# Second layer's state-space set-up, spread piece by piece over the first layer's MLP

## The chip, the cores and the metric

The kernel runs on the 8 cores of one Trainium2 chip. All cores run the same program on their own tokens and exchange nothing. The metric is the device time of the slowest core in microseconds, as the median of the runs shown. The engines are named as the profile names them: PE (TensorE), DVE (VectorE), ACT (ScalarE), POOL (GpSimd), SP (SyncE, which here only issues DMAs).

## What is computed

Two layers with shared weights are applied to context and latent tokens; each core holds 1536 tokens of width 1024. Cut to what matters here:

```python
def layer(x, mod, p, lam_init, ctx, angs):
    h = rmsnorm(x, p['norm1_g']) * (1.0 + sc1) + sh1
    mix, st = token_mixers(h, p, lam_init, ctx, angs)   # three attentions and a state-space mixer
    x = x + g1 * mix
    h = rmsnorm(x, p['norm2_g']) * (1.0 + sc2) + sh2
    x = x + g2 * sq_relu_mlp(h, p)                      # relu(h @ w1) ** 2 @ w2
    return x, st

def ssm_scan(u, a_re, a_im, log_dt, b_re, b_im, c_re, c_im, h0):
    dt = jnp.exp(log_dt)[:, None]
    a_bar = jnp.exp(lax.complex(a_re, a_im) * dt)
    b_bar = ((a_bar - 1.0) / lam)[..., None] * lax.complex(b_re, b_im)
    ...
```

The state-space mixer of the kernel works with tables: powers of `a_bar`, sines and cosines, and small matrices made from `b_bar`, `c` and those powers. They depend on the weights alone. Making them is called the set-up, or the build, below. The first layer's is made at the very start; the second layer's is made beside the first layer's MLP. Their results go through DRAM (`tab_dr`, `prm_dr`) and are read back in the second layer's attention part.

## The kernel before

**The MLP (L1793 to L1834).** It goes through 4 quarters `q` of the hidden width. Each quarter has 24 tiles of the first product (3 groups of 512 tokens `g`, 8 tiles `j`) and 24 tiles of the second (`g`, 8 tiles `f`). This makes 192 tiles, and the text calls the place of each a slot: slot 48q + 8g + j for a first-product tile, 48q + 24 + 8g + f for a second-product tile. A tile is 8 matmuls of 128x128 by 128x512 in bf16.
- First product: PE (L1800) writes a PSUM bank, ACT takes the relu (L1810) into one of four buffers `rl`, DVE squares it (L1816) into `aT`.
- Second product: PE (L1824) writes a bank from `aT`, DVE adds it to the residual `Xt` (L1833). ACT has no work there.
- The PSUM banks 0 to 6 go round (`next_bank`), so PE can start a tile only when the tile seven before it has been taken from its bank. ACT needs the square of four tiles before for its buffer. Bank 7 is kept for the row sums of the norms (L608) and for the set-up.

Each engine works through its own list in order, and waits on semaphores.

**The set-up.** `BUILD` is the list of its steps: ld, dt, adt, arg, mag, red, sin, pow, cf, gin, then for j = 0 to 3: prod, tr 0, tr 1, mm 0, mm 1, out; last zero. What each step is:
- ld, out (SP, `sp_build`): loads, and stores of the finished matrices. SP has no MLP work and simply waits for them in order. The step sin has stores of tables too (L704, L705).
- dt, mag, sin (ACT, L719 to L733): exponentials and sines; sin loads another function table and loads the first one back.
- adt, arg, red, pow, cf, gin (DVE): the arguments, their reduction to one period (red, 12 operations, L781 to L790), powers, coefficients.
- prod j (DVE, L747 and L885): 12 products and sums of 128x512 f32, the last one with the key `("p5", j, 1)`. POOL has a prod j of its own (L959 to L968).
- tr j, r: PE (L914) transposes four blocks of the products, ACT copies the bank (L738). The first one waits for `("p5", j, 1)`.
- mm j, b: PE (L927, L929) makes 16 small f32 matmuls into bank 7; DVE masks and adds them (key `mt` for the first operation, L902 for the last).
- gin and zero (POOL): three memsets (L948 to L950) at gin; one of 128x12288 (L974) and 16 small DMAs (L977) at zero.

**Where the steps stand.** Before the change `build_steps` gives step n of the list to slot 26 + 4n, on every engine alike, after that engine's tile of the slot. So prod 0 stands at slot 66, tr (0, 0) at slot 70, mm (0, 1) at 82 and prod 1 at 90. The whole step of an engine is issued at once:

```python
                    for f in range(8):
                        dve_w2_tile(l, q, g, f)
                        for st in build_steps(l, q * 48 + 24 + g * 8 + f):
                            dve_build(1, st)
```

POOL walks through the same slots without tiles; it issues the weight DMAs (`pool_chunk`, L1847 and L1849) at slots 24 and 48 of each quarter's turn. The first layer's own set-up, at the start of the kernel, uses the same functions without slots.

Of the kernel before, what the change touches and what calls it, by code (L numbers as in the profile page):

```python
# [359 lines left out]
def _emit(book):  # L360
# [380 lines left out]
    def dve_build(l, st):  # L741
        def chain(ins, key):
            ins.then_inc(*v_sb.mark((l, key)))
            return (v_sb, (l, key))
# [13 lines left out]
        elif st == "arg":  # L758
# [5 lines left out]
            for a in range(3):  # L764
                tt(("mg", a), mg[:, a], cf(0).unsqueeze(2).to_broadcast([128, 16, 8]), e[:, a], MUL)
                tt(("an", a), an[:, 0, a], cf(1).unsqueeze(2).to_broadcast([128, 16, 8]), e[:, a], MUL)
            tt("tb", b_tab[:, 0], cf(2).unsqueeze(2).to_broadcast([128, 16, 129]),
               b_k.unsqueeze(1).to_broadcast([128, 16, 129]), MUL)
            for w in sDVE.new((v_sb, (l, "tb"))):
                dve.wait_ge(*w)  # L770
            chain(dve.tensor_scalar(b_ang[:, 384:768], b_ang[:, 0:384], math.pi / 2, None, op0=ADD), "an1")
            chain(dve.tensor_scalar(b_tab[:, 1].rearrange("p q k -> p (q k)"), b_tab[:, 0].rearrange("p q k -> p (q k)"),
                                    math.pi / 2, None, op0=ADD), "arg")
        elif st == "red":
            for i, t in enumerate((b_ang, b_tab[:, 0].rearrange("p q k -> p (q k)"),
                                   b_tab[:, 1].rearrange("p q k -> p (q k)"))):
# [10 lines left out]
                k = tt(("k2", i), t, t, m, ADD)  # L787
                for w in sDVE.new(k):
                    dve.wait_ge(*w)
                chain(dve.tensor_scalar(t, t, 3.1415925, -3.1415925, op0=MIN, op1=MAX), ("k3", i) if i < 2 else "red")  # L790
        elif st == "pow":
# [3 lines left out]
            tt("pw1", fl(1), b_ang[:, 0:384], b_mag, MUL)  # L795
            tt("pw0", fl(0), b_ang[:, 384:768], b_mag, MUL)
        elif st == "cf":
# [38 lines left out]
            t4 = b_tmp[:, 768:1024].rearrange("p (q c) -> p q c", q=16)  # L836
            tt("b0", t1, cr, b_B[:, 0], MUL)
            tt("b1", t2, ci, b_B[:, 1], MUL)
            tt("b2", t3, cr, b_B[:, 1], MUL)
            k = tt("b3", t4, ci, b_B[:, 0], MUL)  # L840
            for w in sDVE.new(k):
                dve.wait_ge(*w)
            tt("Bb0", b_Bb[:, 0], t1, t2, SUB)
            tt("Bb1", b_Bb[:, 1], t3, t4, ADD)
        elif st == "gin":
# [7 lines left out]
            for d, kk in ((0, 1), (1, 128)):  # L853
                tt(("g0", d), tq[:, 0, d], cs[:, :, d, kk], hv[:, :, d, 0], MUL)
                tt(("g1", d), tq[:, 1, d], sn[:, :, d, kk], hv[:, :, d, 1], MUL)
                tt(("g2", d), tq[:, 2, d], cs[:, :, d, kk], hv[:, :, d, 1], MUL)
                k = tt(("g3", d), tq[:, 3, d], sn[:, :, d, kk], hv[:, :, d, 0], MUL)
                for w in sDVE.new(k):
                    dve.wait_ge(*w)
                tt(("g4", d), gv[:, :, d, 0], tq[:, 0, d], tq[:, 1, d], SUB)  # L860
                tt(("g5", d), gv[:, :, d, 1], tq[:, 2, d], tq[:, 3, d], ADD)
            chain(dve.tensor_copy(h0b[:, :, :], h0[:, :, :]), "gin")
        elif st[0] == "prod":
# [5 lines left out]
            for i, (a, t, sg) in enumerate(((0, b_Bb, 1), (1, b_C, -1))):  # L869
                re, im = b_prod[2 * i], b_prod[2 * i + 1]  # L870
                ka = tt(("p0", j, i), b_ta, pw(0, a, j), bc(t, 0, j), MUL)
                kb = tt(("p1", j, i), b_tb, pw(1, a, j), bc(t, 1, j), MUL)
                for w in sDVE.new(kb):
                    dve.wait_ge(*w)
                k = tt(("p2", j, i), re, b_ta, b_tb, SUB)
                for w in sDVE.new(k):
                    dve.wait_ge(*w)
                tt(("p3", j, i), b_ta, pw(0, a, j), bc(t, 1, j), MUL)
                kb = tt(("p4", j, i), b_tb, pw(1, a, j), bc(t, 0, j), MUL)
                for w in sDVE.new(kb):  # L880
                    dve.wait_ge(*w)
                if sg > 0:
                    k = tt(("p5", j, i), im, b_ta, b_tb, ADD)
                else:
                    k = chain(dve.scalar_tensor_tensor(out=im, in0=b_ta, scalar=-1.0, in1=b_tb, op0=MUL, op1=SUB),  # L885
                              ("p5", j, i))
                for w in sDVE.new(k):
                    dve.wait_ge(*w)
        elif st[0] == "mm":
            j, b = st[1], st[2]  # L890
            for w in sDVE.new((pe_sb, (l, "mm", j, b)), (v_sb, (l, "gin")), *([(d_bout, (l, j - 1, 2))] if j else [])):
                dve.wait_ge(*w)
# [1038 lines left out]
    def scalar_program():  # L1931
# [17 lines left out]
        for l in range(2):  # L1949
# [29 lines left out]
            for q in range(4):  # L1979
                for g in range(3):  # L1980
                    for j in range(8):
                        if q == 0 and g == 0:
                            act_sq("n2", l, 2, j)
                        act_w1_tile(l, q, g, j)
                        for st in build_steps(l, q * 48 + g * 8 + j):
                            act_build(1, st)
                    if q == 0 and g == 0:
                        act_r("n2", l, 2)
                for s in range(24):
                    for st in build_steps(l, q * 48 + 24 + s):  # L1990
                        act_build(1, st)
# [8 lines left out]
    def vector_program():  # L2000
        dve.memset(epsc[:, 0:1], EPS).then_inc(*v_set.mark("eps0"))
# [41 lines left out]
        for l in range(2):  # L2043
# [337 lines left out]
```

## Time and profile before

| what | value |
|---|---|
| median of 3 runs | 2090.46 us (2088.1 to 2097.85) |
| profiled execution, its own time | 2086.96 us |
| its span, slowest core (core 3) | 2085.9 us |
| spans of the 8 cores | 2060.4 to 2085.9 us |
| PE busy | 1611.4 us (77%) |
| DVE busy | 1035.6 us (50%) |
| ACT busy | 906.7 us (43%) |
| POOL busy | 493.8 us (24%) |
| chain that ended last | PE 54%, DVE 14%, DMA 10%, issue 7%, ACT 7% |

The span runs from the first to the last instruction of a core. Busy shares are means over the whole span, so they say nothing about a single stage; the first layer's MLP runs from about 793 to 1198 us and the second's from about 1720 to 2059 us. Of a group of matmuls the profile models the end: a group's length is some 0.16 us more than the distance to the start of the next group behind it. Distances between starts are exact, so the text uses these.

### The profile page before, as it was taken

How to read it: one execution, taken by the hardware profiler on the slowest of the kernel's cores; microseconds unless marked ns; L12 is line 12 of the kernel's file. 1: busy time of each engine (PE TensorE's matmuls, PEld its weight loads, DVE VectorE, ACT ScalarE, POOL GpSimd, SP SyncE). 2: the span in 40 equal slices, each digit the busy share in tenths (PEclk: the TensorE clock that was granted, in tenths of full speed). 3: DMA queues.
4: the chain of work that ended last, by engine and by line, in shares of the span. 5: the costliest groups of instructions: out<-in, count | busy, mean ns of one | idle time of the engine just before them, and what ended most of it. 6: DMA issues, size and time to landing. Idle time of an engine off the chain costs nothing.

```text
span 2085.9 us, 25410 instructions; the slowest of 8 cores (2060.4 to 2085.9 us)
## 1 busy us (share of the span) xinstructions
PE 1611.4 (77%) x7766; PEld 723.2 (35%) x7766; DVE 1035.6 (50%) x1876; ACT 906.7 (43%) x1305; POOL 493.8 (24%) x634
## 2 busy tenths in 40 slices
PE   0043668687659899979999976767788899999995
PEld 0043223233323334434444432323332334444442
DVE  2533646376743346575453556456653355332334
ACT  0100327687667834030202135877787923112023
POOL 2243431066541110022222104046541000000000
PEclk9999988899989999989999989989999999999997
DMA  9755164334454260342225255121131052222302
GB/s 187 164 98 101 38 133 76 91 63 85 92 100 88 67 131 11 56 94 52 66 57 98 84 164 78 52 65 46 60 91 52 1 121 40 42 41 48 60 15 121
DMA packets 90724, 163.14 MB, mean 78 GB/s; under 512 B 35952, under 2 KB 55024, under 8 KB 84320
## 3 DMA queue, kind: packets, MB, share of 16 engines
q0 software_dynamic: 37232, 76.11, 22.7%
q1 hardware_dynamic: 53360, 85.40, 12.5%
q8 instruction: 67, 1.10, 0.2%
q14 instruction: 65, 0.53, 0.1%
HBM read 195.55 MB, written 42.01 MB: 114 GB/s over the span
## 4 chain that ended last, share of the span: by engine, by line
PE 54%; DVE 14%; DMA 10%; issue 7%; ACT 7%; SPq 5%; POOL 2%; DVEq 0%; ACTq 0%; POOLq 0%
PE pp L1824 15%; PE pp L1800 14%; PE pp L1395 5%; PE pp L1416 4%; DVE Qr L747 3%; PE pp L1778 3%; PE pp L1154 3%; DMA Xr<-tab_dr 3%; SPq L1726 2%; DMA prm_dr<-Qr 2%; PE pp L1504 2%; DMA ndgv<-Kr 1%; PE pp L927 1%; DVE Hr L637 1%; DMA h_sb<-h 1%
## 5 line engine op out<-in xcount | busy, mean ns | idle before, releaser
L1429 ACT ACTIVATE Xr<-pp 128x1024 bf16<-128x1024 f32 x416 | 413.9, 1024 | 131.3 <-PE pp L1395 127.5
L1800 PE MATMUL pp<-Hr,Vr 128*128 128x512 bf16 x1536 | 342.6, 383 | 5.4 <-DVE Xr L1833 5.4
L1824 PE MATMUL pp<-Kr,Vr 128*128 128x512 bf16 x1536 | 339.7, 383 | 0.0
L1416 PE MATMUL pp<-Xr,Vr 128*128 128x512 bf16 (+1 forms) x896 | 264.4, 377 | 44.5 <-DVE Xr L1538 44.4
L1395 PE MATMUL pp<-Qr,Kr 128*128 128x512 bf16 (+1 forms) x896 | 260.6, 379 | 43.8 <-ACT Xr L1429 29.1
L1810 ACT ACTIVATE Vr<-pp 128x512 bf16<-128x512 f32 x192 | 113.5, 598 | 358.8 <-PE pp L1800 350.8
L1833 DVE SCALAR_TENSOR_TENSOR Xr<-pp,mod_sb,Xr 128x512 f32<-128x512 f32 x192 | 142.4, 750 | 155.2 <-PE pp L1824 154.0
L1800 PEld LDWEIGHTS pp<-Hr,Vr 128*128 128x128 bf16 x1536 | 151.3, 99 | 189.3 <-issue 14.0
L1824 PEld LDWEIGHTS pp<-Kr,Vr 128*128 128x128 bf16 x1536 | 151.2, 99 | 183.5 <-issue 6.3
L1816 DVE TENSOR_TENSOR Kr<-Vr 128x512 bf16<-128x512 bf16 x192 | 81.9, 440 | 197.6 <-ACT Vr L1810 197.0
L1154 PE MATMUL pp<-Hr,Xr 128*128 128x512 bf16 x480 | 128.5, 420 | 28.9 <-DVE Vr L1117 15.1
L1416 PEld LDWEIGHTS pp<-Xr,Vr 128*128 128x128 bf16 x896 | 88.4, 100 | 156.0 <-issue 76.7
L602 ACT ACTIVATE Nr<-Xr 128x512 bf16<-128x512 f32 x120 | 69.9, 621 | 161.3 <-PE pp L608 153.2
L1395 PEld LDWEIGHTS pp<-Qr,Kr 128*128 128x128 bf16 x896 | 74.6, 100 | 179.5 <-issue 164.5
L747 DVE TENSOR_TENSOR Qr<-Qr 128x512 f32<-128x512 f32 (+6 forms) x166 | 110.1, 700 | 52.0 <-ACT Qr L719 22.4
L738 ACT CAST Qr<-pp 128x512 bf16<-128x512 f32 x16 | 9.4, 586 | 241.9 <-PE pp L914 119.4
L914 PE MATMUL pp<-Qr 128*128 128x128 f32 x64 | 15.4, 388 | 115.1 <-DVE Qr L885 95.7
L631 DVE SCALAR_TENSOR_TENSOR Nr<-Xr,mod_sb,Nr 128x512 f32<-128x512 f32 x96 | 71.1, 751 | 54.7 <-ACT Nr L621 47.2
L1778 PE MATMUL pp<-Hr,Kr 128*128 128x512 bf16 x384 | 85.0, 383 | 0.2 <-DVE Xr L1787 0.2
L1154 PEld LDWEIGHTS pp<-Hr,Xr 128*128 128x128 bf16 x480 | 50.1, 106 | 96.7 <-issue 52.8
L1847 POOL DMA_DIRECT2D Vr<-w x16 | 8.7, 547 | 274.7 <-PE pp L1800 273.4
L608 PE MATMUL pp<-Nr,mats_sb 128*128 128x512 bf16 x120 | 49.4, 433 | 31.2 <-ACT Nr L602 26.9
(196 smaller groups left out, 2052.3 us busy)
## 6 DMA issues: line engine op xcount, KB each, us to landing
Vr<-w POOLq DMA_DIRECT2D x32, 1024.0 KB, 10.6
Vr<-wada POOLq DMA_DIRECT2D x12, 1024.0 KB, 22.6
Xr<-xT SPq DMA_DIRECT2D x6, 2048.0 KB, 25.8
Ur<-wada POOLq DMA_DIRECT2D x48, 256.0 KB, 4.5
Xr<-prm_dr SPq DMA_DIRECT2D x16, 512.0 KB, 3.7
Xr<-tab_dr SPq DMA_DIRECT2D x16, 384.0 KB, 4.5
xpark<-Xr SPq DMA_DIRECT2D x3, 2048.0 KB, 6.3
Xr<-xpark SPq DMA_DIRECT2D x3, 2048.0 KB, 10.1
```

Source lines behind the costliest of these rows:

```text
L631: dve.scalar_tensor_tensor(out=tn[c % 2], in0=Xt[:, g, c, :], scalar=mod[:, l, j0 + 8 + c, cd:cd + 1], in1=rn, op0=MUL, op1=MUL).then_inc( ...
L747: return chain(dve.tensor_tensor(out=out, in0=a, in1=b, op=op), key)
L1154: ins = pe.matmul(bank(b), lhsT=ring[n % RING][:, c, :], rhs=Ht[:, c, g * 512:(g + 1) * 512], start=(c == 0), stop=(c == 7))
L1395: ins = pe.matmul(PP[i % 2][:, at:at + n], lhsT=Kt[:, kt, kc], rhs=Qt[:, g, hs, qc], start=(at % 512 == 0), stop=True, skip_group_check=True)
L1416: ins = pe.matmul(bank(obank(u, e))[:, qc], lhsT=V4[:, vt, h["v"], 64 * e:64 * e + 128], rhs=pT[i % 3][:, at:at + n], start=(k == 0 and j ...
L1429: act.activation(out=pT[i % 3], in_=PP[i % 2][:, :], func=AF.Exp, scale=UNITS[u][1]["sc"]).then_inc(*a_ex.mark((l, i)))
L1778: ins = pe.matmul(bank(b), lhsT=wo[f][:, c, :], rhs=Ht[:, c, g * 512:(g + 1) * 512], start=(c == 0), stop=(c == 7))
L1800: ins = pe.matmul(bank(b), lhsT=W1V[n % 4][:, c, m0:m0 + 128], rhs=Ht[:, c, g * 512:(g + 1) * 512], start=(c == 0), stop=(c == 7))
L1810: act.activation(out=rl[n % 4], in_=bank(PBANK["w1", l, q, g, j]), func=AF.Relu).then_inc(*a_rl.mark((l, q, g, j)))
L1816: dve.tensor_tensor(out=aT[:, j, g * 512:(g + 1) * 512], in0=rl[n % 4], in1=rl[n % 4], op=MUL).then_inc(*v_w1.mark((l, q, g, j)))
L1824: ins = pe.matmul(bank(b), lhsT=W2V[2 + j // 4][:, j % 4, f * 128:(f + 1) * 128], rhs=aT[:, j, g * 512:(g + 1) * 512], start=(j == 0), sto ...
L1833: dve.scalar_tensor_tensor(out=Xt[:, g, f, :], in0=bank(PBANK["w2", l, q, g, f]), scalar=mod[:, l, 40 + f, cd:cd + 1], in1=Xt[:, g, f, :], ...
```

## The change

A table of slots takes the place of the fixed distance of 4, the steps of DVE become generators that stop (`yield`) after each small piece, and DVE and ACT take a step one slot later than PE and POOL. Cut to its core (the `yield` lines not shown stand in adt to gin in the same manner):

```diff
     def dve_build(l, st):
+        for _ in dve_pieces(l, st):
+            pass
+
+    def dve_pieces(l, st):
+
         def chain(ins, key):
...
                 k = chain(dve.tensor_scalar(m, t, 1.0 / TWO_PI, MAGIC, op0=MUL, op1=ADD), ("k0", i))
+                yield
...
             for i, (a, t, sg) in enumerate(((0, b_Bb, 1), (1, b_C, -1))):
                 re, im = b_prod[2 * i], b_prod[2 * i + 1]
                 ka = tt(("p0", j, i), b_ta, pw(0, a, j), bc(t, 0, j), MUL)
+                yield
                 kb = tt(("p1", j, i), b_tb, pw(1, a, j), bc(t, 1, j), MUL)
+                yield
...
                               ("p5", j, i))
+                yield
...
             k = tt(("mt", j, b), b_mt, bank(7).rearrange("p (g d n) -> p g d n", g=2, d=2),
                    b_tri.unsqueeze(1).to_broadcast([128, 2, 2, 128]), MUL)
+            yield
...
+    BUILD_AT = {"dt": 6, "adt": 8, "arg": 9, "mag": 16, "red": 16, "sin": 29, "pow": 36, "cf": 38, "gin": 46, "zero": 146}
+    for j in range(4):
+        BUILD_AT["prod", j] = 52 + 20 * j
+        for n, x in enumerate((("tr", j, 0), ("tr", j, 1), ("mm", j, 0), ("mm", j, 1))):
+            BUILD_AT[x] = 64 + 20 * j + 2 * n
+
     def build_steps(l, slot):
-
-        n = (slot - 26) // 4
-        return [BUILD[n]] if l == 0 and slot >= 26 and (slot - 26) % 4 == 0 and n < len(BUILD) else []
+        return [st for st in BUILD if l == 0 and BUILD_AT.get(st) == slot]
...
-                        for st in build_steps(l, q * 48 + g * 8 + j):
+                        for st in build_steps(l, q * 48 + g * 8 + j - 1):
                             act_build(1, st)
...
     def vector_program():
+        begun = []
+
+        def dve_piece(l, slot):
+
+            begun.extend(dve_pieces(1, st) for st in build_steps(l, slot - 1))
+            while begun:
+                if next(begun[0], "end") != "end":
+                    return
+                begun.pop(0)
...
                         dve_w1_tile(l, q, g, j)
-                        for st in build_steps(l, q * 48 + g * 8 + j):
-                            dve_build(1, st)
+                        dve_piece(l, q * 48 + g * 8 + j)
```

The computation and every instruction stay the same; only the places in the lists of PE, ACT, DVE and POOL change. SP's list is the same.

DVE around the product block of j = 0. `Kr<-Vr` is the square of a first-product tile, `Xr<-pp,mod_sb,Xr` the addition of a second-product tile, `Qr<-Qr 128x512` an operation of the product block, and the first `Qr<-pp,Qr` the operation `mt` of mm (0, 0). Before:

```order
L1816 TENSOR_TENSOR Kr<-Vr 128x512 x4
L747 TENSOR_TENSOR Qr<-Qr 128x512 x11
L885 SCALAR_TENSOR_TENSOR Qr<-Qr 128x512
L1816 TENSOR_TENSOR Kr<-Vr 128x512 x5
L1833 SCALAR_TENSOR_TENSOR Xr<-pp,mod_sb,Xr 128x512 x7
L747 TENSOR_TENSOR Qr<-pp,Qr 128x512
```

Now, the end of the same block:

```order
L752 TENSOR_TENSOR Qr<-Qr 128x512
L1843 TENSOR_TENSOR Kr<-Vr 128x512
L752 TENSOR_TENSOR Qr<-Qr 128x512
L1843 TENSOR_TENSOR Kr<-Vr 128x512
L910 SCALAR_TENSOR_TENSOR Qr<-Qr 128x512
L1843 TENSOR_TENSOR Kr<-Vr 128x512 x5
L752 TENSOR_TENSOR Qr<-pp,Qr 128x512
L1843 TENSOR_TENSOR Kr<-Vr 128x512
L752 TENSOR_TENSOR Qr<-Qr 128x256
```

The 12 operations stood in one block behind the tile of slot 66; now one stands behind the tile of each slot from 53 to 64, and `mt` behind that of slot 69.

PE at the same place. Before (L914 are the transposes tr (0, 0) and tr (0, 1), L927 begins mm (0, 0)):

```order
L1800 MATMUL pp<-Hr,Vr 128x512 x184
L914 MATMUL pp<-Qr 128x128 x4
L1800 MATMUL pp<-Hr,Vr 128x512 x8
L1824 MATMUL pp<-Kr,Vr 128x512 x24
L914 MATMUL pp<-Qr 128x128 x4
L1824 MATMUL pp<-Kr,Vr 128x512 x32
L927 MATMUL pp<-Qr 128x128
```

Now:

```order
L1827 MATMUL pp<-Hr,Vr 128x512 x136
L941 MATMUL pp<-Qr 128x128 x4
L1827 MATMUL pp<-Hr,Vr 128x512 x16
L941 MATMUL pp<-Qr 128x128 x4
L1827 MATMUL pp<-Hr,Vr 128x512 x16
L954 MATMUL pp<-Qr 128x128
```

The first transposes stood behind 23 tiles of the quarter (slot 70), four tiles behind DVE's block; now they stand behind 17 (slot 64), in the slot in which DVE issues the last operation of the block. The steps are 2 tiles apart, where they were 4.

POOL at the step gin. `Vr<-w` are weight chunks: L1847 those of the first product, L1849 those of the second. Before:

```order
L1849 DMA Vr<-w 128x4096 x2
L1847 DMA Vr<-w 128x4096 x2
L1849 DMA Vr<-w 128x4096 x2
L948 MEMSET Qr 128x8x64
L949 MEMSET Qr 64x8x128
L950 MEMSET Qr 64x8x128
```

Now:

```order
L1879 DMA Vr<-w 128x4096 x2
L975 MEMSET Qr 128x8x64
L976 MEMSET Qr 64x8x128
L977 MEMSET Qr 64x8x128
L1881 DMA Vr<-w 128x4096 x2
L986 TENSOR_TENSOR Qr<-Qr 128x512
```

The memsets of gin, which wait for DVE, now stand ahead of the DMA of the second quarter's second-product weights.

## Rows read from the trace of the kernel before

**Rows 1.** Stretches: length, busy (instructions) of PE, PEld, DVE, ACT, POOL; PEclk, DMA, GB/s.

```profile
810.80:1178.16 367.36, 337.62 (x1570) 159.56 (x1568) 193.99 (x334) 67.00 (x109) 78.36 (x74) 0.95 0.30 66
1736.86:2040.76 303.90, 303.90 (x1410) 137.77 (x1409) 111.78 (x192) 55.39 (x93) 6.34 (x12) 1.00 0.22 42
```

**Rows 2.** PE timeline: start us, length us, line, operation, count, [idle before <-releaser].

```profile
810.79 27.79 PE L1800 MATMUL pp<-Hr,Vr 128*128 128x512 bf16 x128
...
895.82 31.16 PE L1800 MATMUL pp<-Hr,Vr 128*128 128x512 bf16 x136 [5.45 <-DVE Xr L1833]
935.56 1.09 PE L914 MATMUL pp<-Qr 128*128 128x128 f32 x4 [8.58 <-DVE Qr L885]
...
945.18 0.60 PE L914 MATMUL pp<-Qr 128*128 128x128 f32 x4
...
952.62 0.48 PE L927 MATMUL pp<-Qr 64*128 64x128 f32 x2
...
954.98 7.08 PE L1824 MATMUL pp<-Kr,Vr 128*128 128x512 bf16 x32
...
989.41 1.09 PE L914 MATMUL pp<-Qr 128*128 128x128 f32 x4 [4.17 <-DVE Qr L885]
990.29 3.62 PE L1824 MATMUL pp<-Kr,Vr 128*128 128x512 bf16 x8
993.70 5.87 PE L1800 MATMUL pp<-Hr,Vr 128*128 128x512 bf16 x24
...
1045.49 1.09 PE L914 MATMUL pp<-Qr 128*128 128x128 f32 x4 [6.02 <-DVE Qr L885]
...
1099.17 1.09 PE L914 MATMUL pp<-Qr 128*128 128x128 f32 x4 [4.34 <-DVE Qr L885]
```

**Rows 3.** Timeline of DVE, same MLP: tile operations, red, and product blocks.

```profile
804.92 1.76 DVE L1816 TENSOR_TENSOR Kr<-Vr 128x512 bf16<-128x512 bf16 x5
...
829.07 0.43 DVE L1816 TENSOR_TENSOR Kr<-Vr 128x512 bf16<-128x512 bf16 x1 [1.30 <-ACT Vr L1810]
...
840.41 0.75 DVE L1833 SCALAR_TENSOR_TENSOR Xr<-pp,mod_sb,Xr 128x512 f32<-128x512 f32 x1 [0.56 <-PE pp L1824]
...
870.29 2.72 DVE L1833 SCALAR_TENSOR_TENSOR Xr<-pp,mod_sb,Xr 128x512 f32<-128x512 f32 x4
...
879.07 0.55 DVE L781 TENSOR_SCALAR Qr<-Qr 128x768 f32<-128x768 f32 x1
...
893.78 1.24 DVE L790 TENSOR_SCALAR Qr<-Qr 128x2064 f32<-128x2064 f32 x1
...
919.20 1.02 DVE L1816 TENSOR_TENSOR Kr<-Vr 128x512 bf16<-128x512 bf16 x1 [1.30 <-ACT Vr L1810]
...
921.34 13.05 DVE L747 TENSOR_TENSOR Qr<-Qr 128x512 f32<-128x512 f32 x11
934.50 0.69 DVE L885 SCALAR_TENSOR_TENSOR Qr<-Qr 128x512 f32<-128x512 f32 x1
```

**Rows 4.** Groups by shape, DVE, 921 to 925 and 1091 to 1094 us.

```profile
L747 DVE TENSOR_TENSOR Qr<-Qr 128x512 f32<-128x512 f32 x3 | 4.8, 1624 | 0.1
...
L747 DVE TENSOR_TENSOR Qr<-Qr 128x512 f32<-128x512 f32 x5 | 4.0, 816 | 0.3
```

**Rows 5.** Timeline of POOL, same MLP: POOL's second block begins and ends.

```profile
971.19 1.06 POOL L959 TENSOR_TENSOR Qr<-Qr 128x512 f32<-128x512 f32 x1 [29.95 <-DMA prm_dr<-Qr]
...
982.13 1.66 POOL L968 TENSOR_SCALAR Qr<-Qr 64x512 bf16<-64x512 f32 x1 [0.16 <-POOL Qr L968]
```

**Rows 6.** Timeline of PE, elsewhere: waits near 2 us and the matmuls behind.

```profile
599.78 0.59 PE L1395 MATMUL pp<-Qr,Kr 128*128 128x512 bf16 x2 [2.06 <-ACT Xr L1429]
...
1462.96 0.59 PE L1416 MATMUL pp<-Xr,Vr 128*128 128x512 bf16 x1 [2.24 <-DVE Xr L1538]
1463.34 1.06 PE L1395 MATMUL pp<-Qr,Kr 128*128 128x512 bf16 x2
```

**Rows 7.** DMA issues of the page: the MLP's weights, KB each, us to landing.

```profile
Vr<-w POOLq DMA_DIRECT2D x32, 1024.0 KB, 10.6
```

More of the change, by code:

```diff
@@ L787, in dve_build @@
                 k = tt(("k2", i), t, t, m, ADD)
+                yield
                 for w in sDVE.new(k):
@@ L790, in dve_build @@
                 chain(dve.tensor_scalar(t, t, 3.1415925, -3.1415925, op0=MIN, op1=MAX), ("k3", i) if i < 2 else "red")
+                yield
         elif st == "pow":
@@ L795, in dve_build @@
             tt("pw1", fl(1), b_ang[:, 0:384], b_mag, MUL)
+            yield
             tt("pw0", fl(0), b_ang[:, 384:768], b_mag, MUL)
@@ L806, in dve_build @@
                 dve.wait_ge(*w)
+            yield
             aRe, aIm = b_sa[:, 0, :], b_sa[:, 1, :]
@@ L816, in dve_build @@
             k = tt("c11", cf(11), aIm, aIm, MUL)
+            yield
             for w in sDVE.new(k):
@@ L824, in dve_build @@
             k = chain(dve.reciprocal(cf(15), cf(14)), "c15")
+            yield
             for w in sDVE.new(k):
@@ L836, in dve_build @@
             t4 = b_tmp[:, 768:1024].rearrange("p (q c) -> p q c", q=16)
+            yield
             tt("b0", t1, cr, b_B[:, 0], MUL)
             tt("b1", t2, ci, b_B[:, 1], MUL)
+            yield
             tt("b2", t3, cr, b_B[:, 1], MUL)
             k = tt("b3", t4, ci, b_B[:, 0], MUL)
+            yield
             for w in sDVE.new(k):
@@ L861, in dve_build @@
                 tt(("g5", d), gv[:, :, d, 1], tq[:, 2, d], tq[:, 3, d], ADD)
+                yield
             chain(dve.tensor_copy(h0b[:, :, :], h0[:, :, :]), "gin")
@@ L871, in dve_build @@
                 ka = tt(("p0", j, i), b_ta, pw(0, a, j), bc(t, 0, j), MUL)
+                yield
                 kb = tt(("p1", j, i), b_tb, pw(1, a, j), bc(t, 1, j), MUL)
+                yield
                 for w in sDVE.new(kb):
@@ L875, in dve_build @@
                 k = tt(("p2", j, i), re, b_ta, b_tb, SUB)
+                yield
                 for w in sDVE.new(k):
@@ L878, in dve_build @@
                 tt(("p3", j, i), b_ta, pw(0, a, j), bc(t, 1, j), MUL)
+                yield
                 kb = tt(("p4", j, i), b_tb, pw(1, a, j), bc(t, 0, j), MUL)
+                yield
                 for w in sDVE.new(kb):
@@ L886, in dve_build @@
                               ("p5", j, i))
+                yield
                 for w in sDVE.new(k):
@@ L894, in dve_build @@
                    b_tri.unsqueeze(1).to_broadcast([128, 2, 2, 128]), MUL)
+            yield
             for w in sDVE.new(k):
@@ L1989, in scalar_program @@
                 for s in range(24):
-                    for st in build_steps(l, q * 48 + 24 + s):
+                    for st in build_steps(l, q * 48 + 24 + s - 1):
                         act_build(1, st)
@@ L2082, in vector_program @@
                         dve_w2_tile(l, q, g, f)
-                        for st in build_steps(l, q * 48 + 24 + g * 8 + f):
-                            dve_build(1, st)
+                        dve_piece(l, q * 48 + 24 + g * 8 + f)
             if l == 0:
+                assert not begun
                 dve_h("n1", 1, 1)
```

## The prediction

> **What bounds the kernel now.** I read four views in this order. The chain that ended last is PE in 54% of its steps and DVE in 14%, so the question for the first layer's MLP is what PE waits for there. The stretch view gives the size at once: 176 slots of the MLP (810.8 to the norm sums at 1178.2 us) take 367.36 us in the first layer and the same 176 slots take 303.90 us in the second, where there is no set-up and PE is busy throughout at a granted clock of 1.00, its higher level of 2.4 GHz [rows 1]. A slot is thus 303.90 / 176 = 1.727 us. The timeline of PE then shows where the other 63.5 us are. The set-up's own work on PE is small: four transposes take 0.60 - 0.16 = 0.44 us at the high clock (at 945.18) and a mm step 2.36 us (952.62 to 954.98), and there are 8 of each: 8 x 0.44 + 8 x 2.36 = 22.4 us [rows 2]. The rest, 63.5 - 22.4 = 41.1 us, is what the set-up costs by its place. It has two parts:
> - Five waits for DVE: 5.45 + 8.58 + 4.17 + 6.02 + 4.34 = 28.6 us [rows 2]. The first is DVE doing the 12 operations of red in one go (879.07 to 895.0, some 16 us), while the addition that would free PE's bank stands behind them; the seven banks are worth 12.1 us. The other four are the transposes waiting for the last operation of a product block: that block takes 13.05 + 0.1 + 0.69 us behind a tile of slot 66, and the transposes follow four slots later, 6.9 us [rows 3].
> - The clock after them. Behind each wait the matmuls run at half rate (1.2 GHz) for a time: after the 4.17 us wait the transposes take 0.88 instead of 0.44, the next tile 3.41 instead of 1.73, the three behind it 5.87 - 0.16 = 5.71 instead of 5.18: 2.65 us. After the first wait it is 31.16 - 0.16 - 17 x 1.727 = 1.6 us [rows 2]. The remainder of the 41.1 us, 12.5 us, is nearly all this.
>
> **The change part by part.** No instruction is added, so the 22.4 us stay, and everything below is about the 41.1 us. T is the moment when PE has done a tile.
>
> Red and the early steps. They stand one piece per slot at slots 9 to 28. Red's pieces are from 0.55 to 2.3 us (a 2064-wide f32 product; the plain ones 1.24) and last 16 us as a block [rows 3]; with twelve tile operations between them, each 0.33 us from start to start for a square ((1.76 - 0.43) / 4) and 0.66 for an addition ((2.72 - 0.75) / 3), 7 x 0.33 + 5 x 0.66 = 5.6 us [rows 3], DVE needs about 21.5 us for slots that PE does in 12 x 1.73 = 20.7. DVE comes to them about 2 us late, since the norm of the third token group has held it. It is then some 3 us behind, against 12.1 us of banks. So the first wait, 5.45 us, goes. The step sin moves to slot 30, a second-product slot, where ACT has no tile to delay. Cost taken: nothing. The cover is the banks; if it were gone the price is the old wait of 5.45 us at most.
>
> The transposes tr (j, 0). DVE issues p5 in slot 64 + 20j, behind its own tile of that slot, and PE's transposes stand directly behind the same tile. So PE must now wait each time, by the length of a chain. In a first-product slot (64 and 104) the square starts 829.07 - (810.79 + 10 x 1.727) = 1.01 us after T; p5 starts 0.33 later, lasts 0.69, and the signal to PE takes 935.56 - 935.19 = 0.37: 2.40 us [rows 2, 3]. In a second-product slot (84 and 124) the addition starts 840.41 - (810.79 + 17 x 1.727) = 0.26 us after T, then 0.66 + 0.69 + 0.37: 1.98 us [rows 2, 3]. Four waits: 2 x 2.40 + 2 x 1.98 = **8.8 us**. They replace 23.1 us.
>
> The step mm (j, 1). It needs `mt` of mm (j, 0), which DVE now does behind the tile one slot before. That same chain of 2.40 or 1.98 us runs against one tile of 1.73: 2 x 0.67 + 2 x 0.25 = **1.8 us**. tr (j, 1) and mm (j, 0) need ACT's copy, which stands one slot earlier and ends in time; nothing.
>
> DVE beside POOL. POOL's product block starts about 4.6 us after the last result of the previous j is stored and lasts 12.6 us (971.19 to 983.8) [rows 5], which now puts it beside DVE's own block: about slots 75 to 82, 95 to 102, 115 to 122, and 51 to 58 for j = 0. While POOL does its own two-input operations a DVE product takes 1.62 us, beside POOL's last, one-input operations 0.82 [rows 4], and alone 0.69; a square takes 1.02 instead of 0.43 [rows 3]. Counted from start to start (0.1 less each), a slot under the worst of this needs 0.92 + 1.52 = 2.5 us in the first product and 0.66 + 1.52 = 2.2 in the second, so DVE falls behind by 0.75 or 0.48 us a slot for about 5 slots, and then regains 0.78 or 0.45 a slot until p5. At the transposes of j = 0 nothing is left, of j = 1, 2, 3 at most 0.6, 0.7 and 2.0: between 0 and 3.3 us. I take **1.5 us**, since most DVE products beside POOL in the trace are nearer 0.82 to 1.4 than 1.62. The GPSIMD Engine Reference of the Trainium skill (Key points) says that GpSimd shares its SBUF interfaces with VectorE, with contention for VectorE instructions in a two-port mode or with two SBUF inputs. By this alone all of POOL's block would count, and the sum would be a gain of 15.1 us, a rival below; the 0.82 us row speaks against the full price [rows 4].
>
> The clock. No wait of 2 us stands in the MLP of before, so its price is bounded by other places. After a wait of 2.06 us in the attention part the pairs of matmuls stay at 0.43 us apart, so nothing is lost; after one of 2.24 us they run at 0.86 us apart, half rate [rows 6]. So a wait of 2.0 to 2.4 costs between 0 and 2.65 us, four of them 0 to 10.6. I take two of four at 2.3: **4.6 us**.
>
> POOL. gin now stands ahead of the second quarter's weights, so their DMA starts some 8 us later; PE needs them 24 slots, 41 us, after its old issue, and these 1 MB loads land after 10.6 us in the median [rows 7]. zero stands ahead of the small weights of the second layer, whose loads move by 19 us within 90 us of room. Both nothing. SP only waits for others, as before.
>
> **The sum.** 41.1 - 8.8 - 1.8 - 1.5 - 4.6 = 24.4 us less. Against the profiled execution's own time, 2086.96, that gives 2062.6 us. Its time is 3.5 us under the median of the runs shown, so the forecast for the median is 2090.46 - 24.4 = **2066.1 us**. Everything after the MLP waits for its last tiles, and moves with them.
>
> **The rivals.**
> - *The clock falls at every wait and DVE is late.* Then 41.1 - 8.8 - 1.8 - 3.3 - 10.6 = 16.6 us are gained: 2074. For it: the four waits are on the long side of those that went without a fall.
> - *It never falls.* 41.1 - 8.8 - 1.8 - (0 to 1.5): 29 to 30.5 us, 2060 to 2061.5. For it: PE is densely busy ahead of each wait.
> - *POOL slows DVE for its whole block.* At the full price for 12.6 us, 7.3 slots, DVE is late at p5 by 7.3 x 0.48 - 2 x 0.45 = 2.6 us (j = 1), 7.3 x 0.75 - 1.7 x 0.78 = 4.2 (j = 2) and 5 x 0.75 + 2.3 x 0.48 - 2 x 0.45 = 4.0 (j = 3). That is 10.8 us instead of 1.5, and 15.1 us gained: 2075.
> - *Nothing is gained*, because what shortens is given back where the second layer starts, in a load that keeps its own time: 2090. Against it: the next loads wait for the norms' results.
> - *DVE becomes the bound: slower.* If POOL's blocks spread over the whole of DVE's (they slow one another), all 48 product slots run at the worst rate: 28 first-product slots x 0.75 + 20 second-product x 0.48 = 30.6 us late, every transpose waits for it, and the clock falls each time. That costs 30.6 + 10.6 + 10.6 = 51.8 against 41.1: 10.7 us slower, 2101. It decides from the point where a DVE product has a mean of 1.6 us over its block; in the trace of before the mean of the worst block is 13.05 / 11 = 1.19 [rows 3].
> - That the change does not do what it says is excluded by the order of the instructions, shown above.
>
> **How the numbers follow.** A measurement of this kernel can tell about 0.5%, 10.4 us, from no change. Chances: forecast 0.44, falls every time 0.17, never falls 0.20, slowed whole block 0.09, nothing gained 0.06, slower 0.04. The first four are all faster by more than 10.4 us: 0.90. The range reaches from 2056 (30.5 us gained, and 4 us for the distance between a profiled execution and a median) to 2078 (15.1 us gained, and 3 us); it leaves out the last two cases, one chance in ten.
>
> **What the profile would show.** Right: no wait of PE in slots 48 to 63; four waits of 1.8 to 2.5 us (as the profile counts them, 0.16 less than mine) ahead of the transposes, released by DVE's scalar-tensor-tensor p5; waits of 0.1 to 0.6 us ahead of the second mm of each j; the 176 slots in about 343 us; products of DVE, one behind each tile operation, of 0.7 to 1.6 us. Wrong: transposes that wait over 4 us, waits at ordinary tiles for a square or an addition of DVE, weights landing late, or an MLP of 343 us with the second layer starting no earlier.

## The result, and the profile after

The changed kernel takes 2069.05 us in the median of 4 runs (2063.68 to 2071.15), against 2090.46 before, 21.4 us less; the ratio is 0.989 with a 95% interval of 0.987 to 0.992. Executions in which the cores of one die showed a lower granted clock and took some per cent longer are left out, here and in the medians below. The forecast was 2066.1 us, 24.4 less. The profiled execution took 2068.92 us, on core 0 as its slowest. Its stretch view, with the columns of [rows 1], for the same 176 slots of the first and of the second layer:

```profile
812.85:1153.46 340.61, 326.41 (x1539) 156.39 (x1568) 194.85 (x334) 67.25 (x109) 81.82 (x74) 0.99 0.33 71
1718.80:2022.70 303.90, 302.42 (x1381) 137.77 (x1408) 111.85 (x192) 55.47 (x93) 6.37 (x12) 1.00 0.22 42
```

The first stretch is 340.61 us where 343 was forecast, and the second takes as long as before. All eight cores agree: 339.9 to 343.9 us, mean 341.8, where before they had 367.4 to 369.9, mean 368.5. The MLP thus gained 26.7 us. All of that reaches the end: from the end of the stretch to the end of the span the cores take 906.9 us in the mean, and took 907.4 before, so nothing is given back where the second layer starts. PE's timeline of core 0 there, with the columns of [rows 2]:

```profile
913.67 0.63 PE L941 MATMUL pp<-Qr 128*128 128x128 f32 x4 [2.24 <-DVE Qr L910]
914.14 3.62 PE L1827 MATMUL pp<-Hr,Vr 128*128 128x512 bf16 x16
...
927.86 0.46 PE L954 MATMUL pp<-Qr 64*128 64x128 f32 x2 [0.30 <-DVE Qr L752]
...
956.15 0.63 PE L941 MATMUL pp<-Qr 128*128 128x128 f32 x4 [1.60 <-DVE Qr L910]
956.61 3.62 PE L1851 MATMUL pp<-Kr,Vr 128*128 128x512 bf16 x16
...
999.05 0.63 PE L941 MATMUL pp<-Qr 128*128 128x128 f32 x4 [2.38 <-DVE Qr L910]
999.52 3.62 PE L1827 MATMUL pp<-Hr,Vr 128*128 128x512 bf16 x16
...
1013.24 0.46 PE L954 MATMUL pp<-Qr 64*128 64x128 f32 x2 [0.30 <-DVE Qr L752]
...
1044.07 0.63 PE L941 MATMUL pp<-Qr 128*128 128x128 f32 x4 [4.14 <-DVE Qr L910]
1044.53 5.30 PE L1851 MATMUL pp<-Kr,Vr 128*128 128x512 bf16 x16
```

The 5.45 us wait behind red is gone and four waits ahead of the transposes take the place of 8.58, 4.17, 6.02 and 4.34 us [rows 2]. Two are of the size that was forecast (1.8 to 2.5 us), the one of 1.60 is a little under it, and the last is far over. Two tiles (x16) behind a wait take 3.62 us, the full clock, except behind the last: 5.30.

That is core 0, and the other cores are not all like it. The first wait is 2.24 us on every core, but on six of the eight the clock falls behind it; the third is 3.4 us on two cores and the fourth 3.5 us on three. Core 7, its first and its fourth wait:

```profile
907.39 0.63 PE L941 MATMUL pp<-Qr 128*128 128x128 f32 x4 [2.24 <-DVE Qr L910]
907.86 5.30 PE L1827 MATMUL pp<-Hr,Vr 128*128 128x512 bf16 x16
...
1039.87 0.63 PE L941 MATMUL pp<-Qr 128*128 128x128 f32 x4 [3.48 <-DVE Qr L910]
1040.34 3.62 PE L1851 MATMUL pp<-Kr,Vr 128*128 128x512 bf16 x16
```

### The profile page after: what moved, and what is told of

The parts are those of the page before. It is cut to its first block, busy times and chain, and to the rows that moved or that the text cites. A ratio compares the mean times of both kernels' runs of the same rounds, so it can differ in the third digit from the quotient of the medians.

```text
span 2067.8 us, 25267 instructions; the slowest of 8 cores (2031.8 to 2067.8 us)
## 1 busy us (share of the span) xinstructions
PE 1592.1 (77%) x7623; PEld 721.4 (35%) x7766; DVE 1036.1 (50%) x1876; ACT 907.7 (44%) x1305; POOL 498.3 (24%) x634
## 4 chain that ended last, share of the span: by engine, by line
PE 55%; DVE 12%; DMA 10%; issue 8%; ACT 7%; SPq 5%; POOL 2%; another core or an unknown queue 1%; DVEq 0%; ACTq 0%; POOLq 0%
PE pp L1851 16%; PE pp L1827 15%; PE pp L1422 5%; PE pp L1443 4%; PE pp L1181 3%; DMA Xr<-tab_dr 3%; PE pp L1805 3%; SPq L1753 2%; DMA prm_dr<-Qr 2%; PE pp L1531 2%; DVE Qr L752 2%; DMA ndgv<-Kr 2%; ACT Nr L602 1%; DMA h_sb<-h 1%; ACT Qr L1266 1%
## 5 line engine op out<-in xcount | busy, mean ns | idle before, releaser
L1851 PE MATMUL pp<-Kr,Vr 128*128 128x512 bf16 x1504 | 335.5, 381 | 1.9 <-issue 0.3
L1827 PE MATMUL pp<-Hr,Vr 128*128 128x512 bf16 x1503 | 334.5, 379 | 1.9 <-issue 0.3
L1422 PE MATMUL pp<-Qr,Kr 128*128 128x512 bf16 (+1 forms) x865 | 255.7, 382 | 46.7 <-ACT Xr L1456 29.8
L1843 DVE TENSOR_TENSOR Kr<-Vr 128x512 bf16<-128x512 bf16 x192 | 90.1, 476 | 189.8 <-ACT Vr L1837 189.3
```

The lines of the kernel that those rows point to most:

```text
L1422: ins = pe.matmul(PP[i % 2][:, at:at + n], lhsT=Kt[:, kt, kc], rhs=Qt[:, g, hs, qc], start=(at % 512 == 0), stop=True, skip_group_check=True)
L1827: ins = pe.matmul(bank(b), lhsT=W1V[n % 4][:, c, m0:m0 + 128], rhs=Ht[:, c, g * 512:(g + 1) * 512], start=(c == 0), stop=(c == 7))
L1843: dve.tensor_tensor(out=aT[:, j, g * 512:(g + 1) * 512], in0=rl[n % 4], in1=rl[n % 4], op=MUL).then_inc(*v_w1.mark((l, q, g, j)))
L1851: ins = pe.matmul(bank(b), lhsT=W2V[2 + j // 4][:, j % 4, f * 128:(f + 1) * 128], rhs=aT[:, j, g * 512:(g + 1) * 512], start=(j == 0), sto ...
```

## The fourth wait: VectorE beside GpSimd

The fourth block of DVE's products stands in slots 113 to 124, and POOL's block of the same j falls into it. DVE's timeline of the changed kernel there:

```profile
1027.50 1.55 DVE L752 TENSOR_TENSOR Qr<-Qr 128x512 f32<-128x512 f32 x1
1028.97 1.48 DVE L1843 TENSOR_TENSOR Kr<-Vr 128x512 bf16<-128x512 bf16 x1
1030.37 1.75 DVE L752 TENSOR_TENSOR Qr<-Qr 128x512 f32<-128x512 f32 x1
1032.05 1.27 DVE L1843 TENSOR_TENSOR Kr<-Vr 128x512 bf16<-128x512 bf16 x1
...
1042.58 0.74 DVE L1860 SCALAR_TENSOR_TENSOR Xr<-pp,mod_sb,Xr 128x512 f32<-128x512 f32 x1
1043.24 0.68 DVE L910 SCALAR_TENSOR_TENSOR Qr<-Qr 128x512 f32<-128x512 f32 x1
```

POOL's timeline, its second and its fourth block:

```profile
945.08 1.48 POOL L986 TENSOR_TENSOR Qr<-Qr 128x512 f32<-128x512 f32 x1 [11.79 <-DMA prm_dr<-Qr]
946.71 1.58 POOL L987 TENSOR_TENSOR Qr<-Qr 128x512 f32<-128x512 f32 x1
...
1026.23 1.06 POOL L986 TENSOR_TENSOR Qr<-Qr 128x512 f32<-128x512 f32 x1 [28.28 <-DMA prm_dr<-Qr]
1027.45 1.05 POOL L987 TENSOR_TENSOR Qr<-Qr 128x512 f32<-128x512 f32 x1
```

A product takes 1.55 or 1.75 us instead of 0.68 and a square 1.48 or 1.27 instead of 0.43, while POOL's first two operations keep their 1.06. DVE has not one idle gap from 1027 to p5 at 1043.24, and p5 is what PE waits for. In the second block (from 945.08, second-product slots) it is the other way round. This is DVE's timeline beside it:

```profile
946.02 0.75 DVE L1860 SCALAR_TENSOR_TENSOR Xr<-pp,mod_sb,Xr 128x512 f32<-128x512 f32 x1 [0.38 <-PE pp L1851]
946.69 0.68 DVE L752 TENSOR_TENSOR Qr<-Qr 128x512 f32<-128x512 f32 x1
```

DVE's product stays at 0.68 and POOL's operations stretch from 1.06 to 1.48 and 1.58. The difference in what DVE does there is its tile operation: a square reads two SBUF tiles, an addition one SBUF tile and PSUM. The Trainium skill (SBUF — State Buffer, Who interferes with whom) has a DVE instruction with two SBUF inputs contend with a GpSimd one that reads SBUF, and says that the order of issue decides which of the two is held up. The trace agrees in kind: 1.75 us is about 0.68 + 1.06, one product behind one whole operation of POOL.

The third block meets POOL's in the same way (products of 1.55 and 1.76 us from 984.06), yet its wait is only 2.38 us. It regains the lost time among squares, which leave DVE more idle time per slot than additions do; the fourth block has to regain it among the additions of slots 120 to 124, and comes 2.5 us late.

## The experiments

Two theories stood at the start. **A**: the gain comes from where the steps stand (a product block starts 12 slots ahead of its transposes instead of 4); pieces as such bring nothing and cost a chain behind the last piece. **B**: the pieces bring it, as a block in one go holds up the tile operations. Times of the 176 slots are the mean of the eight cores; "profiled" is the profiled execution's time.

| kernel | profiled, us | 176 slots, us | the rest, us |
|---|---|---|---|
| before | 2086.96 | 368.5 | 1718.4 |
| the change | 2068.92 | 341.8 | 1727.1 |
| the change again | 2062.36 | 342.4 | 1719.9 |
| e1 whole steps | 2061.09 | 336.3 | 1724.8 |
| e2 red whole | 2063.62 | 343.2 | 1720.4 |
| e3 POOL shifted | 2058.76 | 338.4 | 1720.4 |
| e4 last three together | 2074.89 | 352.2 | 1722.7 |
| e5 PE's steps a slot later | 2056.68 | 333.2 | 1723.5 |
| e6 whole, POOL behind | 2045.17 | 329.9 | 1715.3 |
| e7 red in pieces, rest whole, POOL behind | 2040.50 | 327.1 | 1713.4 |
| e8 pieces, POOL behind | 2055.30 | 337.1 | 1718.2 |
| e9 PE's steps one slot apart | 2084.57 | 366.4 | 1718.1 |

e1 to e5, e8 and e9 stand on one profiled execution each, and two executions of the same kernel differ by 6.6 us here (the change, and again). So the kernels are compared by their 176 slots.

**e1: every DVE step in one go, at its new slot.**

```diff
-                if next(begun[0], "end") != "end":
-                    return
+                for _ in begun[0]:
+                    pass
```

> The changed kernel with the same table of slots, but VectorE does each step whole, in the slot in which its first piece stood (adt at slot 9, red at 17, the product blocks at 53, 73, 93, 113). The same 176 slots of the first MLP take 340.6 us in the changed kernel's slowest core, against 326.3 us for tiles and set-up alone. Theory A (it is the distance from VectorE's block to the use that counts, and the seven banks and four relu buffers cover a block of 9 to 13 us): the product blocks are done five slots before the transposes, so the four waits of 1.6 to 4.1 us there vanish; red, 16 us at once, costs up to 2 us; the stretch is 327 to 332 us, shorter than the change's. Theory B (the small pieces are what gives the gain): tiles wait for squares and additions behind each block, 3 us or more at each of the five blocks, and the stretch is 345 us or more.

336.3 us, 5.5 less than the change; so B falls. But it was not the 327 to 332 of A: a wait of 4.1 us for an addition was left, beside one of 1.9 behind red. PE's timeline, then DVE's:

```profile
847.00 32.97 PE L1851 MATMUL pp<-Kr,Vr 128*128 128x512 bf16 x149 [1.91 <-ACT Vr L1837]
...
987.56 9.55 PE L1827 MATMUL pp<-Hr,Vr 128*128 128x512 bf16 x31 [4.12 <-DVE Xr L1860]
```

```profile
972.13 12.70 DVE L752 TENSOR_TENSOR Qr<-Qr 128x512 f32<-128x512 f32 x11
984.93 1.56 DVE L910 SCALAR_TENSOR_TENSOR Qr<-Qr 128x512 f32<-128x512 f32 x1
```

No transpose waits any more. The third block took 12.70 + 0.1 + 1.56 us, because POOL's ran beside it; while it ran, additions stood behind it and the banks ran out.

**e2: only red in one go** (`and slot != 17` on the condition above).

> Only the step red is done whole again, at slot 17; every other piece stays. Red is 16 us on VectorE. By the prediction's reading the old wait of 5.45 us came from red standing in the second-product slots, where 7 banks (12.1 us) are the only cover. At slot 17, in first-product slots, four relu buffers come on top (11 tiles, 19 us), less the 2 to 3 us that VectorE is late. Theory A: a wait of 0 to 2 us near slot 29 and a stretch of at most 3 us more than the change (340 to 344 us). Theory B (pieces are what removed that wait): a wait of 4 us or more and a loss of clock behind it, 346 us or more.

343.2 us, 1.4 more, with one wait of 1.55 us released by ACT's relu. Even whole, red costs 1.5 us at its new place and not 5.45: the place brings 3.9 us of that wait, the pieces the last 1.5.

**e3: POOL's product steps 12 slots later in POOL's own list.**

```diff
-                for st in build_steps(l, s):
+                for st in build_steps(l, s - 12 if s >= 64 and s < 140 else -1 if 52 <= s < 64 else s):
```

> Only GpSimd's product blocks are moved 12 slots later (slots 64, 84, 104, 124), behind VectorE's blocks. Theory A (VectorE's lateness at the fourth block comes from GpSimd running beside it): all of VectorE's products take 0.68 to 0.69 us, the wait at the fourth transposes falls from 4.14 us to 1.6 to 1.8 us and its loss of clock of 1.7 us goes; the stretch is 4 us shorter, about 336.5 us. The other three waits stay as they are (2.2, 1.6, 2.4 us). Rival (the fourth wait comes from something else, as the weight loads): it stays at 4 us.

338.4 us. The fourth wait fell from 4.14 to 1.60 us, and no slow tiles stand behind it. The other part missed: POOL has no slots. It goes through its list as soon as its own waits let it, so its third block still began at 978.81 us (core 0), beside DVE's, and the third wait was 2.59. Counted from the start of the stretch, POOL's blocks began 0, 1.7, 2.1 and 8.4 us later than in the change on that core, and not 12 slots, 20.7 us. The fourth thus met DVE's additions and no longer its squares: DVE's products there take 0.68 us but for one of 0.84, and POOL's own of 128x512 take 1.21 to 1.59 (core 5). Parting the two blocks takes a wait on DVE's block itself.

**e4: the last three products of a block together in slot 64 + 20j.**

```diff
-        BUILD_AT["prod", j] = 52 + 20 * j
+        BUILD_AT["prod", j] = 54 + 20 * j
...
                 tt(("p3", j, i), b_ta, pw(0, a, j), bc(t, 1, j), MUL)
-                yield
+                if i == 0:
+                    yield
                 kb = tt(("p4", j, i), b_tb, pw(1, a, j), bc(t, 0, j), MUL)
-                yield
+                if i == 0:
+                    yield
```

> The last three products of each block stand together in slot 64 + 20j (the block begins two slots later), so the transposes wait about 1.6 us longer: 3.2 to 4.0 us instead of 1.6 to 2.4. It asks what such a wait costs in clock. Waits of 1.6, 2.2 and 2.4 us in the changed kernel cost nothing behind them, one of 4.1 us 1.7 us. Theory A (the clock falls somewhere between 2.4 and 4.1 us of waiting): at least two of the waits have matmuls at half rate behind them, 1.5 to 2.7 us each; the stretch is 340.6 + 4 to 6 for the waits + 3 to 8 for the clock, 348 to 355 us. Theory B (the 4.1 us wait was a chance, waits of this size are mostly free): 345 to 347 us.

352.2 us, with waits of 3.64, 4.29, 3.78 and 5.56 us on the profiled core: each grew by the two products (1.4) or more, and the clock fell behind them (transposes 1.09 us at three of the four, as in [rows 2]; behind the second, two tiles of 5.30). The eight cores differ, from 347.8 to 354.4 us: on core 5 nothing is lost behind waits of 3.42 and 3.76 us. The expectation took waits of 2.2 us as free, which holds on core 0 of the change but not on six of its cores. What stands between PE's last tile and p5 goes into PE's wait, as A has it.

**e5: all of PE's steps one slot later** (`65 + 20 * j + 2 * n`).

> The changed kernel with all of PE's steps one slot later (65, 67, 69, 71 + 20j), POOL as it is. A tile of 1.73 us now lies between the last piece and the transposes. Theory A (each wait is a chain that runs against PE's own tiles): the waits of 2.24, 1.60, 2.38 and 4.14 us become 0.5, 0, 0.65 and 2.4 us, the 0.3 us waits ahead of the second mm stay, and the 176 slots take 330 to 333 us. Rival (the wait moves along with the steps, because DVE is behind by more than the profile shows): the waits stay at 1.6 to 4.1 us and the stretch at 340 to 343 us.

333.2 us. The waits became 0.51, 0, 1.71 and 1.87 us: the first two are the old ones less one tile, as expected; the third is a microsecond longer than expected (0.65) and the fourth half a microsecond shorter (2.4). POOL's blocks keep their own time and met DVE's elsewhere: on core 0 the slowed products of the third block stand in slots 97 to 100 instead of 96 to 99, nearer to p5, and in the fourth the squares slowed are two instead of three.

e8, e6 and e7 share an edit that makes POOL's product wait for DVE's of the same j ("POOL behind"), on top of e3's. It stands in a function that both layers use, so it also acts on the first layer's own set-up at the start of the kernel.

```diff
-            for w in sPOOL.new((v_sb, (l, "gin")), (g_sb, (l, "Qz1")), *([(d_bout, (l, j - 1, 2))] if j else [])):
+            for w in sPOOL.new((v_sb, (l, "gin")), (g_sb, (l, "Qz1")), (v_sb, (l, ("p5", j, 1))), *([(d_bout, (l, j - 1, 2))] if j else [])):
```

**e8: the change with POOL behind.**

> The changed kernel, pieces and all, but POOL's product of each j waits for DVE's last product of the same j. It tells POOL's share from that of the pieces. Theory A (the late fourth wait is DVE behind POOL's block; the waits of 1.6 to 2.2 us are the chain behind the last piece, with no share of POOL): four waits of 2.24, 1.60, 2.0 to 2.3 and 1.60 us ahead of the transposes, two of 0.3 us, every DVE product 0.68 us, and the 176 slots take 327.1 + 8.2 = 335 to 337 us. Rival (POOL has no part in the fourth wait): 4.1 us stays, and 340 to 343 us. Against the two kernels with whole steps and POOL behind (329.9 and 327.1 us), what is left over is the price of the last piece standing beside the transposes.

Waits of 2.24, 0.30, 1.60, 2.03, 0.30 and 1.60 us, on every core. So POOL's share in the change's waits is (2.38 - 2.03) + (4.14 - 1.60) = 2.9 us. The stretch, at 337.1, is just over the range (335 to 337), by the clock: three cores take 336.0 and five 337.7 with the same waits to 0.01 us. PE's timeline of e8 on core 2 and then on core 0:

```profile
903.56 0.63 PE L941 MATMUL pp<-Qr 128*128 128x128 f32 x4 [2.24 <-DVE Qr L910]
904.02 3.62 PE L1827 MATMUL pp<-Hr,Vr 128*128 128x512 bf16 x16
```

```profile
902.27 0.63 PE L941 MATMUL pp<-Qr 128*128 128x128 f32 x4 [2.24 <-DVE Qr L910]
902.74 5.30 PE L1827 MATMUL pp<-Hr,Vr 128*128 128x512 bf16 x16
```

**e6: whole steps and POOL behind. e7: red in pieces, the rest whole, POOL behind, the second mm a slot later.** The edit of e7 beside the two above:

```diff
+                if next(begun[0][1], "end") == "end":
+                    begun.pop(0)
+                elif begun[0][0] == "red":
+                    return
...
-            BUILD_AT[x] = 64 + 20 * j + 2 * n
+            BUILD_AT[x] = (64, 66, 68, 71)[n] + 20 * j
```

> Each DVE step whole at its new slot, and POOL's product of each j now waits for DVE's last product of the same j, so that the two blocks do not run beside one another. Theory A (the place of the steps brings the gain, the pieces cost something, and what was left in the run with whole steps was DVE slowed by POOL): the 4.11 us wait for an addition of DVE near 179 us goes, every DVE product takes 0.68 us, POOL's operations 1.06 us, only the wait of 1.5 to 1.9 us behind red and two of 0.3 us stay, and the 176 slots take 329 to 332 us: 9 to 12 less than the change, a ratio to the kernel before of 0.982 to 0.985. Theory B (a block of eleven products in one go holds PE up whatever POOL does): the 4.11 us wait stays, and the 176 slots take 336 us as in the run with whole steps.

> The candidate: red in pieces, every other DVE step whole, POOL's product behind DVE's of the same j, and the second mm of each j three slots behind the first instead of two. Theory A: no wait over 0.3 us is left, and the 176 slots take 303.9 + 22.4 = 326.3 us and up to 2 more: 326 to 328.5, a ratio to the kernel before of 0.980 to 0.983. Theory B (blocks in one go cost what the pieces save): 336 us or more. If red's pieces are what costs little here, this kernel is 1.5 to 3 us shorter than the one with all steps whole.

e6 takes 329.9 us on every core, with 1.92 (behind red), 0.30 and 0.30 us of waiting; e7 takes 327.1 on every core, with no wait above 0.25 us. Both are what A expected of the stretch. The stretch of e7 (core 3), and DVE's block as it now runs:

```profile
804.80:1131.90 327.10, 325.91 (x1570) 156.27 (x1569) 191.79 (x334) 66.80 (x109) 75.93 (x74) 1.00 0.34 74
```

```profile
885.56 7.88 DVE L752 TENSOR_TENSOR Qr<-Qr 128x512 f32<-128x512 f32 x11
893.55 0.69 DVE L910 SCALAR_TENSOR_TENSOR Qr<-Qr 128x512 f32<-128x512 f32 x1
894.42 10.91 DVE L1843 TENSOR_TENSOR Kr<-Vr 128x512 bf16<-128x512 bf16 x11 [0.17 <-DVE Qr L910]
```

The block needs 8.7 us, and the squares that stood behind it are caught up beside POOL (0.99 us each) well within the banks. Timed against the kernel before, on one chip: the change 0.986 (0.984 to 0.989), e6 0.977 (0.974 to 0.979), e7 0.976 (0.974 to 0.978). Medians are 2061.8, 2041.7 and 2040.9 us against 2089.1. Both beat the change; e6 and e7 cannot be told apart by the time, only by their stretches.

Both ratios are better than was expected (0.982 to 0.985 and 0.980 to 0.983). Against the change, e6 and e7 gain 20.1 and 20.9 us, and their stretches only 12.5 and 15.3 (against the change again). Of the remaining 5.6 to 7.6 us the MLP explains nothing. A gain outside it stands at the start of the kernel, in the first layer's own set-up. There DVE's first product block also ran beside POOL's; the change (core 0), then e6 (core 2):

```profile
93.14 12.68 DVE L752 TENSOR_TENSOR Qr<-Qr 128x512 f32<-128x512 f32 x11 [21.49 <-DMA tab_dr<-Qr]
105.94 1.56 DVE L910 SCALAR_TENSOR_TENSOR Qr<-Qr 128x512 f32<-128x512 f32 x1
```

```profile
91.07 7.89 DVE L752 TENSOR_TENSOR Qr<-Qr 128x512 f32<-128x512 f32 x11 [19.73 <-DMA tab_dr<-Qr]
99.07 0.69 DVE L910 SCALAR_TENSOR_TENSOR Qr<-Qr 128x512 f32<-128x512 f32 x1
```

From its first product to p5's end the block takes 14.35 us on every core of every kernel without the new wait, and 8.70 on every core of e6, e7 and e8. The last product block of that set-up ends at 187.5 to 191.2 us (means over the cores) in these three, and at 193.9 to 196.3 in the others. No run has the wait in one layer alone, so what share of the whole time it brings is not shown.

**e9: PE's four steps one slot apart** (`64 + 20 * j + n`), otherwise the change.

> The changed kernel with PE's four steps of each j one slot apart (64, 65, 66, 67 + 20j) instead of two. Theory A (the distance of two slots is what covers the chain from PE over DVE or ACT back to PE): a chain of 2.0 to 2.4 us now runs against no tile at all for the second mm (4 waits of 1.8 to 2.4 us instead of 0.3), and ACT's copies run against one tile less (0 to 0.6 us each): 7 to 11 us more waiting, and 0 to 5 us of clock with it, so the 176 slots take 348 to 356 us. Rival (the distance does nothing, as the placing of DVE's blocks alone counts): 340 to 342 us.

366.4 us: nearly all of the gain is gone. The waits grew as expected, from 10.96 to 20.83 us (core 5, twelve of them), but the clock cost 17 us and not 0 to 5. PE's timeline, core 5:

```profile
902.68 0.63 PE L941 MATMUL pp<-Qr 128*128 128x128 f32 x4 [2.24 <-DVE Qr L910]
903.14 3.29 PE L1827 MATMUL pp<-Hr,Vr 128*128 128x512 bf16 x8
907.81 0.63 PE L941 MATMUL pp<-Qr 128*128 128x128 f32 x4 [1.37 <-ACT Qr L738]
908.27 1.89 PE L1827 MATMUL pp<-Hr,Vr 128*128 128x512 bf16 x8
911.53 0.46 PE L954 MATMUL pp<-Qr 64*128 64x128 f32 x2 [1.37 <-ACT Qr L738]
...
913.96 3.45 PE L1827 MATMUL pp<-Hr,Vr 128*128 128x512 bf16 x8
919.43 0.46 PE L954 MATMUL pp<-Qr 64*128 64x128 f32 x2 [2.02 <-DVE Qr L752]
```

One tile (x8) takes 1.89 us at the high clock; of the three here one does, and the others take 3.29 and 3.45. Behind a single wait of 2.24 us the clock fell on some cores and not on others; in e9 it fell on every core, and again behind later waits. So the second slot between PE's steps is worth 24.6 us, on this base of pieces; that is about what the whole change brought.

## Why the prediction was right, and where its steps were off

The total came out 2.95 us above the forecast, the MLP 1.2 us below it. Each term against what the runs show, with 0.16 us added to each wait as the prediction counts them:

- **The set-up's own work**, 22.4 us. e7, with no wait left, has 327.1 - 303.9 = 23.2. The second mm of each j takes 2.56 us (927.86 to 930.42 in the change) and not 2.36, which makes the 0.8.
- **Red**, taken as free: right, no wait in its slots. e2 shows that its new place alone would have left 1.55 us.
- **The transposes**, 2.40, 1.98, 2.40, 1.98: without POOL (e8) they are 2.40, 1.76, 2.19, 1.76, in all 8.1 instead of 8.8. The chain from PE's tile over DVE's tile operation to p5 was the right mechanism, and e4 and e5 move the wait by what they put into the chain or take out of it.
- **The second mm**, 1.8: it is 2 x 0.46 = 0.9, and the wait in the second-product slots does not exist.
- **DVE beside POOL**, 1.5: it is 2.9, within the bounds of 0 to 3.3 but at their upper end. The fourth block alone was 2.5 us late, where the prediction had 2.0 at most. This is the step that missed. It chose the middle of its bounds, as "most DVE products beside POOL in the trace are nearer 0.82 to 1.4 than 1.62", which was read from blocks of products in one go. And it priced a square beside POOL at 1.02 us, where the trace after has 1.27 and 1.48: DVE went 2.87 us from product to product (1027.50, 1030.37, 1033.24), not 2.5. (Its own rows give 0.92 + 1.52 = 2.44, so 0.71 and 0.45 us a slot instead of its 0.75 and 0.48; that moves its bounds by some tenths.) Among additions it was the other way: it counted 0.48 us a slot and up to 0.6 at the second block, which costs nothing, as POOL gives way there. The whole-block price of 10.8 us does not appear.
- **The clock**, 4.6: on core 0, 340.6 - 327.1 - 10.96 - 6 x 0.16 = 1.6 us, all of it behind the fourth wait; as a mean over the cores 2.8, most of it behind the first and the fourth wait. The bounds (0 to 10.6) held; "two of four at 2.3" was too dear.
- **POOL's and SP's DMAs, the norm's end, the weights**: nothing waits for them, as forecast.

The errors nearly cancel: -0.7 for the transposes, -0.9 for the second mm, +1.4 for POOL, -1.8 for the clock, +0.8 for the set-up's work make -1.2. That the MLP came out so close is in part luck; the mechanism, waits of PE for a chain over DVE, is what the traces show.

The rest of the kernel decides how the MLP's gain appears in the total. The two profiled executions differ by 18.0 us and the medians by 21.4, less than the MLP's 26.7. The profiled ones differ in what lies ahead of the MLP: its 176 slots begin at 784.8 to 810.8 us on the eight cores of before (mean 800.0) and at 789.2 to 818.5 after (mean 806.0), though nothing is changed there; the change again has a mean of 802.5. What sets that scatter was not tried, and the 2.95 us by which the total exceeds its forecast are less than it.

The prediction didn't see that the pieces, of which the change speaks first, cost more than they bring. Between e8 and e6 only they differ: 337.1 against 329.9 us. A product block in one go takes 8.7 us against 12.1 us of banks, if POOL is kept off it; in twelve pieces it ends in the very slot of the transposes. It is this end that costs: with one more tile between it and the transposes (e5) 341.8 became 333.2 us. Pieces that start some slots earlier were not tried, so that pieces must lose to a block in one go is not shown. Pieces help red alone, which at 16 us is longer than the banks.

## What to carry to other kernels

- Where an engine's step feeds PE, ask first how many of PE's tiles lie between the step's last instruction and its consumer. One tile more took 1.7 us off a wait (e5), and one tile less between PE's steps brought back 24.6 us (e9).
- In these runs cutting into pieces helped only the block that is longer than the buffers that cover it (red). Before cutting, compare the block, at its undisturbed speed, with banks times slot.
- An engine that walks a list without slots (POOL here) runs when its waits let it. To keep it off another engine's block, give it a wait on that block's result, not a later place in its list (e3 against e8). If both layers share the function, the wait acts in both.

## What was not expected of the hardware

- **Who is slowed, DVE or POOL, depends on what stands between the contending instructions.** With squares between the products, DVE's go from 0.68 to 1.55 and 1.75 us and POOL's first two operations keep 1.06; with additions from PSUM between them, DVE keeps 0.68 and POOL goes to 1.48 and 1.58. The fourth block shows both: beside squares in the change, beside additions in e3. In a block of products in one go both are slowed (1.15 us a product in e1, POOL's 1.22 to 1.52). That the kind of tile operation decides this is argued from these rows; no run changed that alone, and DVE also has idle time between its operations in the one case and none in the other.
- **The same wait does or doesn't cost clock.** Behind a wait of 2.24 us the next 16 matmuls took 3.62 us on three cores and 5.30 on five, in one execution with otherwise equal waits (e8), and in the change the same wait cost clock on six cores. Longer ones are not always dearer: waits of 3.43 and 3.48 us on core 7 of the change cost nothing. The single waits of 1.60 us cost nothing in the change and in e8, on any core; of the twelve in e9, 17 us of clock came with 20.8 us of waiting. Why the one wait costs and the other doesn't stays open.
